# A two-layer streaming-encoder trunk on eight cores: first attention in plain fp32 from eight more landing places, bias on ScalarE's queue, second layer's columns in halves of 64 rows

### What does this kernel compute?

```python
for l in range(2):                                  # D = 1024, 512 tokens, chunks of 64
    h = rmsnorm(x, norm_mix[l])
    z = h @ w_in[l]                                 # 512 q | 128 k | 128 v | 512 pool channels
    q, k, v, p = split(z)
    s = q @ k.T * 64**-0.5 + bias                   # 8 heads, 2 kv heads, keys: own and previous chunk
    m = max(max(s), sink)
    a = exp(s - m) / (sum(exp(s - m)) + exp(sink - m)) @ v
    pooled = (trailing_mean(p, windows=(2, 4, 8, 16)) - p) @ pool_w[l] * pool_scale[l]
    x = x + concat(a, pooled) @ w_o[l]
    h = rmsnorm(x, norm_ffn[l])
    x = x + (silu(h @ w_gate[l]) * (h @ w_up[l])) @ w_down[l]      # 2816 wide
return rmsnorm(x, norm_final)
```

### Which lines change?

- The first eight pieces (EARLY) land in the places where w_hi and w_lo lie later, the others of the first layer in the nine raw places. So 17 pieces have a place without a wait. Piece 17 waits until TensorE is done with piece 8, the last one of w_o.
- The first layer's attention (pieces 0 to 8) is multiplied in plain fp32 from the landed pieces. Only pieces 9 to 41 are split; a split part's place is taken when TensorE is done with the piece that lay there.
- The bias tables are built ahead of the first product, and go through DRAM by ScalarE's DMA queue. All small tables come in one transfer (tabs) on that queue. x comes in one transfer; the sum of squares is added up by VectorE and no longer by GpSimd. Half of the pool tables' rows are cleared by GpSimd and not loaded.
- The order in which the late places come free is another (LATE_ORDER).
- In the second layer q, w_o, gate, up and w_down put one half of the columns on rows 0 to 63 and the other on rows 64 to 127, each summed over all k tiles, by matmuls of 256 columns (w_o: 512). The folds of the units go; sigmoid and gating work on 128 x 128 tiles, which one transpose turns. The mean squares of the two halves are added by a matmul with `fold`.
- The final gain is spread on the chip by transposes of a column table. The end works on 128 rows x 512, and the two halves of the output are stored by two queues. w_o's and w_down's columns are laid out anew.

Cut to its core:

```diff
-LATE_ORDER = (3, 7, 0, 4, 1, 5, 2, 6, 8, 9)
+LATE_ORDER = (1, 5, 2, 6, 3, 7, 0, 4, 8, 9)
...
+        with ExitStack() as attention:
+            attention.enter_context(nc.sbuf_tensor("below_attention", [P, EARLY * PIECE], F32))
+            xg0 = attention.enter_context(nc.sbuf_tensor("xg0", [P, KT, 3 * CH], F32))
+            mixed0 = attention.enter_context(nc.sbuf_tensor("mixed0", [P, KT, P], F32))
+        with ExitStack() as feed_forward:
             def split(name, shape):
+                return feed_forward.enter_context(nc.sbuf_tensor(name, shape, F32R))
             w_hi = split("w_hi", [P, SPLIT, PIECE])
             w_lo = split("w_lo", [P, SPLIT, PIECE])
             a_hi = split("a_hi", [P, FT, P])
             a_lo = split("a_lo", [P, FT, P])
+            x_hi = split("x_hi", [P, KT, P])
+            x_lo = split("x_lo", [P, KT, P])
+        late = sb("late", [P, LATE, PIECE])
...
         def buffer_of(n):
+            if n < EARLY:
+                return RAW + n // 2 + n % 2 * SPLIT
             if n < NP:
-                return n % RAW
+                return (n - EARLY) % RAW
             at = (n - NP) % RING
-            return (NP + at) % RAW if at < RAW else RAW + LATE_ORDER[at - RAW]
+            return (NP - EARLY + at) % RAW if at < RAW else RAW + LATE_ORDER[at - RAW]
...
                 if n == 4:
-                    sp.dma_start(tables[:, :], pool_mat_in).then_inc(pool_loaded, 16)
+                    sp.dma_start(pool_rows[0:CH, :], pool_own_in).then_inc(pool_loaded, 16)
+                    sp.dma_start(pool_rows[BAND:P, :], pool_older_in).then_inc(pool_loaded, 16)
                     sp.dma_start(pool_w_sb[:, :, :, :], pool_w).then_inc(pool_loaded, 16)
-                if n == RAW - 2:
-                    sp.wait_ge(bias_rows_ready, 1)
-                    for h in range(2):
-                        rows = bias_dram.ap().rearrange("(h q n) -> h q n", h=2, q=BIAS_ROWS)[h]
-                        sp.dma_start(rows, bias_rows[h * CH:h * CH + BIAS_ROWS, :, :].rearrange("p j r -> p (j r)")).then_inc(bias_stored, 16)
-                if n in (RAW, RAW + 1):
-                    h = n - RAW
-                    if h == 0:
-                        sp.wait_ge(bias_stored, 32)
-                    row = NT * REL
-                    for j in range(NT):
-                        shifted = bass.AP(bias_dram, h * BIAS_ROWS * row + j * REL + CH - 1,
-                                          [[row - STEP, CH // STEP], [row - 1, STEP], [1, WIN]])
-                        sp.dma_start(bias_by_key[h * CH:(h + 1) * CH, j, :], shifted).then_inc(bias_loaded, 16)
-                if n == RAW - 1:
-                    sp.wait_ge(squares_summed, 1)
-                if RAW <= n < NP + RAW:
-                    sp.wait_ge(lo_dve, n - RAW + 1)
-                    sp.wait_ge(lo_pool, n - RAW + 1)
-                elif NP + RAW <= n < NP + RING:
+                if n < EARLY + RAW:
+                    pass
+                elif n == EARLY + RAW:
+                    sp.wait_ge(piece_done, EARLY + 1)
+                elif n < NP + RAW:
+                    sp.wait_ge(lo_dve, split_count(n - RAW))
+                    sp.wait_ge(lo_pool, split_count(n - RAW))
+                elif n < NP + RING:
                     i = LATE_ORDER[n - NP - RAW]
-                    user = NP - 1 if i >= 2 * SPLIT else max(m for m in range(NP) if m % SPLIT == i % SPLIT)
+                    user = NP - 1 if i >= EARLY else max(m for m in range(GU0, NP) if place(m) == i % SPLIT)
...
-                for part, signal in zip(piece_parts(n), [loaded[buffer_of(n)]] + late_loaded.get(n, [])):
+                for part, signal in zip(piece_parts(n), [loaded[buffer_of(n)]] + part_loaded.get(n, [])):
                     sp.dma_start(piece(n)[:, part], source[:, part]).then_inc(signal, 16)
-            sp.wait_ge(own_heads_ready, 1)
-            sp.dma_start(final_gain[0:CH, :], gain_final).then_inc(final_loaded, 16)
             sp.wait_ge(y_first_ready, 1)
             sp.wait_ge(y_second_ready, 1)
-            sp.dma_start(out, y[0:CH, :]).then_inc(out_stored, 16)
...
+            def split_hi(n):
+                if n < GU0 + SPLIT:
+                    a.wait_ge(piece_done, 2 * (n - GU0) + 2)
+                else:
+                    a.wait_ge(piece_done, n - SPLIT + 1)
+                a.wait_ge(loaded[buffer_of(n)], landed(n))
+                a.activation(w_hi[:, place(n), :], piece(n), ACT.Copy).then_inc(hi_ready, 1)
...
+            a.dma_start(tabs[:, :], tabs_in).then_inc(tabs_loaded, 16)
...
+            a.activation(bias_rows.rearrange("p (v j) r -> p v j r", v=2),
+                         banks[:, 4:6, :].rearrange("p v (j r) -> p v j r", j=2)[:, :, :, 0:REL], ACT.Copy).then_inc(bias_rows_ready, 1)
+            a.wait_ge(bias_rows_ready, 1)
             for h in range(2):
+                rows = bias_dram.ap().rearrange("(h q n) -> h q n", h=2, q=BIAS_ROWS)[h]
+                a.dma_start(rows, bias_rows[h * CH:h * CH + BIAS_ROWS, :, :].rearrange("p j r -> p (j r)")).then_inc(bias_stored, 16)
+            a.wait_ge(bias_stored, 32)
+            row = NT * REL
+            for h in range(2):
+                for j in range(NT):
+                    shifted = bass.AP(bias_dram, h * BIAS_ROWS * row + j * REL + CH - 1,
+                                      [[row - STEP, CH // STEP], [row - 1, STEP], [1, WIN]])
+                    a.dma_start(bias_by_key[h * CH:(h + 1) * CH, j, :], shifted).then_inc(bias_loaded, 16)
             a.wait_ge(squares_summed, 1)
...
+                    a.wait_ge(piece_done, L * NP)
+                a.activation(squares1[:, c * HALF:(c + 1) * HALF], down[c], ACT.Square, scale=D ** -0.5,
+                             accum_out=half_square[:, c:c + 1]).then_inc(half_squared, 1)
+            a.wait_ge(stat_summed, 2)
+            a.activation(rms[:, 4:5], b[0][:, 0:1], ACT.Sqrt, bias=eps[:, 0:1]).then_inc(rms_ready, 1)
+            a.wait_ge(rstd_ready, 5)
+            a.wait_ge(gain_applied, 1)
+            a.activation(y[:, 0:HALF], y[:, 0:HALF], ACT.Copy, scale=rstd[:, 4:5]).then_inc(y_first_ready, 1)
+            a.wait_ge(y_first_ready, 1)
+            a.wait_ge(y_second_ready, 1)
+            a.dma_start(out[:, BANK:D], y[CH:P, :]).then_inc(high_stored, 16)
...
+            def project_first(n, into, older, k0, k1, width):
+                pe.wait_ge(xg_ready, (k1 - 1) // (KT // 2) + 1)
                 arrived(n)
                 for k in range(k0, k1):
+                    mm = pe.matmul(into, xg0[:, k, 0:P], piece(n)[:, (k - k0) * width:(k - k0 + 1) * width], start=k == 0, stop=k == KT - 1)
+                if older is not None:
+                    for k in range(k0, k1):
+                        at = k % 2 * CH
+                        mm = pe.matmul(older[at:at + CH, :], xg0[:, k, P:], piece(n)[:, (k - k0) * width:(k - k0 + 1) * width],
+                                       start=k < 2, stop=k >= KT - 2)
...
+            def project_own(n, into, k0):
+                pe.wait_ge(xg_ready, 7 if n >= NP + GU0 else 6)
+                arrived(n)
+                for k in range(KT // 2):
+                    for h in range(2):
+                        mm = pe.matmul(into[h * CH:(h + 1) * CH, 0:HALF], x_own[:, k0 + k, 0:CH],
+                                       piece(n)[:, k * BANK + h * HALF:k * BANK + (h + 1) * HALF],
+                                       start=k0 + k == 0, stop=k0 + k == KT - 1)
+                mm.then_inc(piece_done, 1)
...
+            def accumulate(n, k0, last):
+                arrived(n)
+                for h in range(2):
+                    for k in range(2):
+                        mm = pe.matmul(b[2 + h], mixed0[:, k0 + k, :], piece(n)[:, (2 * k + h) * BANK:(2 * k + h + 1) * BANK],
+                                       start=False, stop=last and k == 1)
+                    if last and h == 0:
+                        mm.then_inc(half_done, 1)
+                mm.then_inc(piece_done, 1)
...
+            def accumulate_down(n, k0, last):
                 for part in range(parts(n)):
                     arrived(n, part)
+                    for at in range(part * 4 // parts(n), (part + 1) * 4 // parts(n)):
+                        k, c = at // 2, at % 2
+                        for h in range(2):
+                            mm = pe.matmul(down[c][h * CH:(h + 1) * CH, :], act_own[:, k0 + k, :],
+                                           piece(n)[:, (2 * at + h) * HALF:(2 * at + h + 1) * HALF], start=False, stop=last and k == 1)
+                        if last and at == 2:
                             mm.then_inc(half_done, 1)
                 mm.then_inc(piece_done, 1)
...
+            for c in range(2):
+                pe.wait_ge(half_squared, c + 1)
+                mm = pe.matmul(b[0][:, 0:1], fold[:, :], half_square[:, c:c + 1], start=c == 0, stop=c == 1)
+            mm.then_inc(stat_summed, 1)
```

More of the change, by code:

```diff
@@ L47 @@
 REL = CH + WIN - 1
+BAND = 112
 STEP = 8
```

(207 more changed lines are left out.)

1058 lines of the change are left out of this document (402 added, 656 removed).

### What does the profiler show before the change?

The page is one execution under the profiler, slowest core; times in us unless marked ns, Lnnn a source line. Parts: engine busy times, 40 slices in busy tenths (PEclk is TensorE's granted clock), DMA queues, the critical chain, the costliest instruction groups (busy, mean ns, idle before and its releaser), DMA issues.

```text
span 286.0 us, 3152 instructions; the slowest of 8 cores (282.7 to 286.0 us)
## 1 busy us (share of the span) xinstructions
PE 248.2 (87%) x1167; PEld 160.3 (56%) x1167; DVE 151.7 (53%) x176; ACT 138.3 (48%) x179; POOL 121.2 (42%) x56
## 2 busy tenths in 40 slices
PE   0089997688999999999699999997999999999780
PEld 0067986456888888888488865542344434343110
DVE  0971887855899999999599941040201111010003
ACT  2462975854987787775596220155241212130004
POOL 3585362034599999999499920000000000000001
PEclk9999999959999999999799999999999999999998
DMA  6999899999899999999999999999999999999971
GB/s 170 308 330 349 241 297 320 339 346 343 297 336 328 351 330 332 325 343 345 338 339 316 367 343 340 328 333 337 347 354 338 342 344 350 331 337 316 319 230 39
DMA packets 14475, 90.92 MB, mean 318 GB/s; under 512 B 1694, under 2 KB 2238, under 8 KB 4220
## 3 DMA queue, kind: packets, MB, share of 16 engines
q1 hardware_dynamic: 14332, 90.54, 94.8%
q0 software_dynamic: 128, 0.18, 0.4%
HBM read 90.36 MB, written 0.35 MB: 317 GB/s over the span
## 4 chain that ended last, share of the span: by engine, by line
PE 46%; DVE 29%; DMA 16%; ACT 4%; SPq 2%; issue 2%; DVEq 0%; ACTq 0%; POOLq 0%
DVE w_lo L645 18%; PE banks L934 14%; PE banks L903 12%; DMA raw<-in_w_dn 9%; PE banks L878 4%; PE banks L952 4%; PE banks L942 4%; PE banks L1011 3%; DMA work<-bias_scratch 3%; DMA cols<-in_cols 2%; DVE z L656 2%; DVE work L837 2%; ACT w_hi L440 2%; DVE work L835 2%; SPq L403 1%
## 5 line engine op out<-in xcount | busy, mean ns | idle before, releaser
L627 POOL TENSOR_TENSOR w_lo<-raw,w_hi 128x640 fp32r<-128x640 f32 x42 | 113.5, 2731 | 40.5 <-ACT w_hi L440 40.5
L645 DVE TENSOR_TENSOR w_lo<-raw,w_hi 128x1408 fp32r<-128x1408 f32 x42 | 96.0, 2316 | 8.3 <-ACT w_hi L440 8.1
L440 ACT ACTIVATE w_hi<-raw 128x2048 fp32r<-128x2048 f32 x42 | 79.9, 1914 | 11.9 <-PE banks L903 5.5
L878 PE MATMUL banks<-w_hi,x_hi 128*128 128x512 f32 (+1 forms) x128 | 35.2, 401 | 16.2 <-ACT w_hi L440 15.3
L632 POOL TENSOR_TENSOR work<-x,work 64x512 f32<-64x512 f32 x1 | 1.3, 1264 | 113.2 <-DVE x L689 113.2
L878 PEld LDWEIGHTS banks<-w_hi,x_hi 128*128 128x128 f32 x128 | 23.1, 197 | 20.3 <-ACT w_hi L440 15.3
L878 PE MATMUL banks<-w_lo,x_hi 128*128 128x512 f32 (+1 forms) x128 | 31.9, 377 | 0.0
L878 PE MATMUL banks<-w_hi,x_lo 128*128 128x512 f32 (+1 forms) x112 | 29.9, 391 | 0.0
L819 DVE TENSOR_TENSOR work<-banks,work 128x128 f32<-128x128 f32 x11 | 3.2, 291 | 47.2 <-ACT work L570 47.2
L878 PEld LDWEIGHTS banks<-w_lo,x_hi 128*128 128x128 f32 x128 | 23.1, 189 | 4.7
L564 ACT ACTIVATE work<-banks,rstd 128x512 f32<-128x512 f32 x11 | 7.6, 687 | 34.3 <-PE banks L934 34.3
(11 more groups left out here) (143 smaller groups left out, 247.9 us busy)
## 6 DMA issues: line engine op xcount, KB each, us to landing
raw<-in_w_gu SPq DMA_DIRECT2D x31, 1024.0 KB, 15.5
late<-in_w_gu SPq DMA_DIRECT2D x13, 1024.0 KB, 26.2
raw<-in_w_dn SPq DMA_DIRECT2D x11, 1024.0 KB, 9.6
raw<-in_w_in SPq DMA_DIRECT2D x10, 1024.0 KB, 10.3
raw<-in_w_o SPq DMA_DIRECT2D x8, 1024.0 KB, 7.9
late<-in_w_dn SPq DMA_DIRECT2D x7, 1024.0 KB, 33.0
raw<-in_w_dn SPq DMA_DIRECT2D x6, 512.0 KB, 27.8
raw<-in_w_dn SPq DMA_DIRECT2D x4, 256.0 KB, 20.7
```

The lines of the kernel that those rows point to most:

```text
L440: a.activation(w_hi[:, n % SPLIT, part], raw[:, n % RAW, part], ACT.Copy).then_inc(hi_ready, 1)
L627: g_.tensor_tensor(w_lo[:, n % SPLIT, share], raw[:, n % RAW, share], w_hi[:, n % SPLIT, share].bitcast(F32), ALU.subtract).then_inc(lo_po ...
L645: v.tensor_tensor(w_lo[:, n % SPLIT, share], raw[:, n % RAW, share], w_hi[:, n % SPLIT, share].bitcast(F32), ALU.subtract).then_inc(lo_dve, 1)
L878: mm = pe.matmul(bank, left[:, k, at], right[:, n % SPLIT, (k - k0) * width:(k - k0 + 1) * width], start=start and k == 0, stop=stop and k ...
```

### What were the times without the change?

| | |
|---|---|
| time, median of 3 runs | 290.72 us |
| profiled execution, its span | 286.0 us |
| spans of the 8 cores | 282.7 to 286.0 us |
| mean granted TensorE clock | 0.977 to 0.990 |
| TensorE busy | 248.2 us (87%) |
| VectorE busy | 151.7 us (53%) |
| ScalarE busy | 138.3 us (48%) |
| GpSimd busy | 121.2 us (42%) |
| DMA | 90.92 MB, mean 318 GB/s |

### Faster or slower?

Change in run time: +7.3%.

The changed kernel took 311.24 us (median of 4 runs, 310.76 to 311.55) against 290.16 us for the kernel before (median of 3 runs, 289.31 to 290.72): 1.073 times as long, 95% interval 1.070 to 1.075. A fourth run of the kernel before took 315.63 us; runs like it, in which cores ran at a lower granted clock or the time lay well above the others, are left out of all ratios here. The changed kernel is 7% slower, where 2.5% faster was forecast. The profiled span is 309.6 us, 23.6 us more than before.

The account below looks back on a forecast made before the run. The prediction took the weight load to bound the kernel. Early load 4.5 us, less 1 for the piece 17 stop, plus 1 for bytes and 1.5 for the tail gave 6, with later dips 7: 283.5 us, range 278 to 289.

Parts of the forecast that it names:

- with 17 places ahead and the bias on ACT's queue nothing should hold the load: Early weight load: no more waits for buffers to be split or for bias transfers on the sync queue; 4.5 us back.
- the end of the last w_o piece at 59 us: First layer's attention: last w_o piece done at 59 us, close to piece 16's landing at about 60 us.
- the bias wait ahead of the scores: First layer's attention: this wait was to go, helping the last w_o piece end at 59 us; no size of its own.
- The other side: Strongest contrary case: last w_o piece past 65 us, load stops 5 us or more, second layer's 256-wide matmuls slower per column; 291 us.
- TensorE's wait for w_down: Second layer: TensorE catches up with the load and waits 25.8 us; the span ends 11.2 us after that wait.
- the slower one in the first layer: First layer: TensorE was taken to be slower than the weight load, catching up only in the second; no size given.
- The folds: Their 12.2 us go, but this brings nothing, since they lie under the load.
- Load given back early: First two 28 us windows: shortfalls of 4.1 and 3.2 us against 338 GB/s, less 2.5 for start-up; 4.5 us back.
- The stop at piece 17: Load at piece 17, which waits for the last w_o piece: a close call, 1 us taken off the gain.
- Fewer bytes: Load: final gain and part of the tables, about 0.35 MB, no longer loaded; 1 us gained.
- The tail behind the last w_down product: End of kernel: a copy and an addition go, 512-wide steps become 256-wide, two small matmuls added; 1.5 us gained.
- small dips later: Weight load after the early stretch: small dips in its rate, raising the summed gain from 6 to 7 us.

### Why was the prediction wrong?

The forecast was 283.5 us, with 278 to 289 as its range; the changed kernel took 311.24.

**What made the kernel slower.** The bias table's way through DRAM lies on ScalarE's queue while the sync queue issues 17 weight pieces without a wait, and the change also moved VectorE's wait for the bias from just ahead of the softmax to ahead of the scaling of k and v. The eight bias loads of 32 KB land 32.2 us after the first is issued. TensorE is idle from 30.3 to 55.1 us, the last w_o piece ends at 88.4 us in place of 68.2, and the load, with all 17 places full, moves 57, 0 and 1 GB/s in the windows from 62 to 90 us. Since the load bounds the kernel, this hole is the loss. With only six weight pieces queued ahead of the bias, and all else as in the changed kernel, the loads landed in 10.3 us and the one run took 288.49 us, which is the time of the kernel before on that chip. With the bias back on the sync queue and VectorE's wait moved behind the scores, and all else of the change in place, the kernel took 285.26 us, 0.990 times the kernel before, where the change took 1.073 times: 24.0 us less. With the wait moved alone the ratio was 1.022 (14.7 us less), with the queue put back alone 1.049 (7.0 us less); together they give 2.3 us more than the two added. The loss follows the load's stop. From 60 to 95 us the load moved 71 GB/s in the changed kernel, 147 with the queue put back, 200 with the wait moved and 312 with both. Set against 338 GB/s, its rate where nothing stops it, the first three fall 25.0, 17.1 and 11.6 us of load behind the last, and by their ratios they are 24.0, 17.0 and 9.3 us slower than it.

**The step that failed** is "with 17 places ahead and the bias on ACT's queue nothing should hold the load", and with it the end of the last w_o piece at 59 us: it came at 88.4. The forecast treated the other queue as a way around the weights. It took from the profile what the last bias load had needed (8.9 us; in the changed kernel 27.8), and put the bias's way on the new queue at nothing, without a reason. In the profile of before these transfers stood in one line with the weights, so no row there shows what they take beside them. The Trainium skill states the missing rule (DMA: Bandwidth & Descriptors, in Issuing engines are not separate DMA queues): transfers that different engines start run on the same 16 DMA engines and interleave. The traces agree: beside the queued pieces the bias loads took 32.2 us, with those pieces run out 10.3 us. The same page (Queues, rings and completion order) says that each DMA engine takes turns between the queues, packet by packet. By that a queue of larger packets could take most of the time, but no run here shows the single turns.

**The second miss** lies in VectorE's program. The forecast said that "the bias wait ahead of the scores" goes. It was still there, and the change, in lines that the cut diff does not show, had moved it ahead of the scaling of k and v. TensorE had its third piece left to do then, and after that nothing. With the wait put back just ahead of the softmax, the same slow transfer cost 14.7 us less.

**The other side**, given as 291 us, named the last link rightly: the last w_o piece ends past 65 us and the load stops there for 5 us or more. It did not name what would make that piece late, and its size was far off: the piece came at 88.4 us and the load stopped for 27 us. Its second half, slower 256-wide matmuls, did not come: in the changed kernel three pieces of gate and up took 5.33 us, 1.78 each, and before two took 3.58, 1.79 each.

**What held.** That the load bounds the end is borne out by all runs: in each the chain ends in a w_down transfer of 22 to 31 us from issue to landing, and the span 6.6 to 12.5 us behind its landing. But the 25.8 us that the forecast called TensorE's wait for w_down are such a transfer's way: in the kernel before TensorE was busy for 22.58 of them, and all its waits for w_down together were 3.0 us. Nor was TensorE much the slower one in the first layer: from 56 to 160 us the load moved 335 GB/s, nearly as much as later. The folds were 12.2 us of TensorE's time, and without them the second layer took no less, as forecast.

**What the rest of the change was worth.** With the bias back on the sync queue and the wait at the softmax the rest brought 1.0%, 3 us, where 7 were forecast. The terms of the forecast, by that run:

- Load given back early, 4.5 us forecast (its own parts, 1.6 and 3.2, make 4.8). From 28 to 56 us the load moved 320 GB/s and not 299, which is 1.7 us of the 3.2; over the first 28 us it moved 290 and not 288, which is 0.2 us of the 1.6. With the bias on ScalarE's queue the second stretch did reach 338 GB/s, but by the step that cost the rest.
- The stop at piece 17, 1 us forecast, was 2 us. The last w_o piece ended at 64.2 us, not 59, and the places ahead were full at 64.
- Fewer bytes, 1 us forecast: 90.59 MB and not 90.92, which is 1 us at 338 GB/s.
- The tail behind the last w_down product went from 6.8 to 5.1 us: 1.7 us, where 1.5 were forecast.
- The 1 us from small dips later did not come: from 160 to 272 us the load moved 336 GB/s, where the kernel before moved 338 from 160 to 275.

### What carries over to other kernels?

A second issuing queue takes a small transfer out of the line of the first, but not off the DMA engines. Before many megabytes are queued on one, let the small transfers that an engine waits for land (here 1.000 times the kernel before in place of 1.073), or put them in the line where few pieces stand ahead, and the wait for them as late as it can stand (0.990 times). When a wait is moved in an engine's program, look at what now stands behind it: here the same slow transfer cost 14.7 us less when it held the softmax than when it held k and v. And where a load bounds the kernel, look for the one consumer that frees the next place: TensorE's stop of 25 us, from 30 to 55 us, was over when the load stopped in its turn, and the load then stood for 27 us, from 64 to 91.

### What did the runs show of the hardware?

- A transfer of 8 x 32 KB in rows of 512 bytes took 32.2 us beside a full queue of 1 MB pieces, that is 8 GB/s of the 338 moved in that time. It took 11.4 us in the weights' own queue (14.1 in the kernel before), and 10.3 us where the other queue held only six pieces and ran out near 30 us, the landing being at 31.6. A store of 2 x 45 KB went the other way: 7.2 us on the queue of its own, 20.2 us in line behind seven pieces issued ahead of it.
- In the changed kernel TensorE's granted clock was 0.50, that is 1.2 of 2.4 GHz, in the windows from 36 to 59 us, after TensorE had gone idle at 30.3 us; it was at 1.00 again from 60 us on, TensorE having worked since 55. The piece multiplied at the lower clock took 5.17 us, and its successor 3.49. So the long wait cost some 1.7 us on top of its 24.8. The Trainium skill (TensorE: Matmul & The Clock Gate, in What's actually happening) has these two levels, with the lower one for an idle TensorE; the trace agrees.
- The first product of the changed kernel took 5.21 us too, with the granted clock recorded at 1.00; its cause is open.
